# Attention values as stationary weights over 256 queries, with the probabilities scaled by GpSimd before their transposes

## The diff under test

- The exponential's output is scaled in place by GpSimd, tile by tile, with the inverse of its row sums, which VectorE now computes once per tile, right behind the next tile's maximum.
- SyncE's transposes write to buffers that hold 256 queries; the ninth tile of a head is transposed in four parts. The value product follows four tiles behind the scores, once per two tiles, with the values as the stationary operand and 256 columns of probabilities moving. Its output is already channel by query; VectorE copies it to where the output projection reads it. The transposes of outputs are gone.
- There are four buffers of probabilities before the transpose in place of three, and three of 12 x 256 behind it in place of three of 12 x 128.
- The output projection's weights lie where the query latents were, and are loaded by GpSimd behind its scaling of tile 64 (the second tile of head 7), with five of the eleven weight blocks of the next feed-forward layer. The other six follow behind the last score and the last value product.

```diff
--- before.py
+++ after.py
@@ -206,10 +206,10 @@
         self.KT = [self.view(go + 21504 + i * 4096, (2048,), BF16) for i in range(2)]
         self.VH = [self.view(go + 29696 + i * 4096, (16, 128), BF16) for i in range(2)]
         self.QT = [self.view(go + 37888 + i * 3072, (T,), BF16) for i in range(2)]
-        self.QR = [self.view(go + 44032 + i * 3072, (T,), BF16) for i in range(4)]
-        self.PT = [self.view(o, (12, 128), BF16) for o in (wo + 9216, go + 56320, go + 59392)]
-        self.PP = [self.view(o, (T,), BF16) for o in (xb_off, wo + 6 * 4096, go + 62464)]
-        self.OS = self.view(stat_off, (12, 128), BF16)
+        self.QR = [self.view(o, (T,), BF16) for o in (go + 44032, go + 47104, go + 50176, wo + 9216)]
+        self.PT = [self.view(wo + 24576 + i * 6144, (12, 256), BF16) for i in range(3)]
+        self.PP = [self.view(go + 53248 + i * 3072, (T,), BF16) for i in range(4)]
+        self.WO = [self.view(go + 4096 * i, (KC, 256), BF16) for i in range(4)]
 
         self.CKVf = self.view(go + 21504, (2, T), F32)
         self.KRraw = self.view(go + 33792, (T,), F32)
...
@@ -1165,16 +1165,35 @@
         e.wait_ge(*self.krb_done.at(2))
         for i in range(4):
             e.dma_start(out=self.QR[i][64:68, 0:1024], in_=self.dr['onehot']).then_inc(*self.onehot_in[i].up(0, 16))
+        for g in range(72):
+            self.pool_scale(e, g)
+            if g == 64:
+                self.pool_last_heads(e)
+        e.wait_ge(*self.filled.at(('qk', 71)))
+        self.pool_w13(e, 3, 2)
+        e.wait_ge(*self.filled.at(('pv', 7, 4)))
+        for slot in range(6, NSLOT):
+            self.pool_w13(e, 3, slot)
+
+    def pool_last_heads(self, e):
+
+        e.wait_ge(*self.filled.at(('v', 7, 3)))
         for pair in range(4):
-            e.dma_start(out=self.WM[7 + pair], in_=self.dr['w_o'][pair]).then_inc(*self.wj_in[7 + pair].up('w_o', 16))
-
-        e.wait_ge(*self.filled.at(('pv', 7, 8)))
-        e.wait_ge(*self.ot_in[2].at(7))
-        for slot in range(7):
+            e.dma_start(out=self.WO[pair], in_=self.dr['w_o'][pair]).then_inc(*self.wo_in[pair].up('w_o', 16))
+        for slot in (0, 1, 3, 4, 5):
             self.pool_w13(e, 3, slot)
-        for slot in (7, 8, 9, 10):
-            e.wait_ge(*self.filled.at(('y', 4, 2 * (slot - 7) + 1, 2)))
-            self.pool_w13(e, 3, slot)
+
+    def pool_scale(self, e, g):
+
+        h, i = divmod(g, 9)
+        pp = self.PP[g % 4]
+        e.wait_ge(*self.inv_sum.at(g))
+        if i < 8:
+            o = e.tensor_scalar_mul(out=pp, in0=pp, scalar1=self.INVSUM[:, h % 2, i:i + 1])
+        else:
+            for j in range(4):
+                o = e.tensor_scalar_mul(out=pp[:, j * 256:(j + 1) * 256], in0=pp[:, j * 256:(j + 1) * 256], scalar1=self.INVSUM[:, h % 2, 8 + j:9 + j])
+        o.then_inc(*self.p_scaled.up(g))
 
     def pe_mla_rms(self, e, tb, kind, c):
         n = 3 if kind == 'q' else 2
@@ -1403,27 +1422,45 @@
                 o = e.matmul(s[:, j * 256:(j + 1) * 256], lhsT=qr[0:64, qs], rhs=self.KRb[0:64, k0:k0 + 256], start=False, stop=True)
         o.then_inc(*self.filled.up(('qk', g)))
 
-    def pe_values(self, e, h, i):
-
-        g = h * 9 + i
-        pt, vh = self.PT[g % 3], self.VH[h % 2]
-        e.wait_ge(*self.pt_in[g % 3].at(g))
-        if i == 0:
+    LAG = 4
+
+    def unit_tiles(self, h, u):
+
+        pt, o = self.PT[(h * 5 + u) % 3], self.ps[6]
+        if u < 4:
+            return [(o[:, 0:256], [(pt[:, n, :], kt) for n, kt in enumerate(self.KTILES)])]
+        return [(o[:, 256 * s:256 * s + 256], [(pt[:, 2 * s + n, :], 8 + 2 * s + n) for n in range(2)]) for s in range(2)]
+
+    def units_due(self, g):
+
+        h, i = divmod(g - self.LAG, 9)
+        return [(h, i // 2)] if g >= self.LAG and (i % 2 or i == 8) else []
+
+    def pt_sig(self, g):
+
+        h, i = divmod(g, 9)
+        return self.pt_in[(h * 5 + i // 2) % 3 * 2 + i % 2]
+
+    def pe_values(self, e, h, u):
+
+        n = h * 5 + u
+        vh = self.VH[h % 2]
+        for i in ((2 * u, 2 * u + 1) if u < 4 else (8,)):
+            e.wait_ge(*self.pt_sig(h * 9 + i).at(h * 9 + i))
+        if u == 0:
             e.wait_ge(*self.v_done.at((h, 2 if h == 0 else 3)))
-        if g and i % 2 == 0:
-            e.wait_ge(*self.o_done.at((h, i // 2 - 1) if i else (h - 1, 5)))
-        for j in range(1 if i < 8 else 4):
-            o6 = self.ps[6][:, (i % 2 + j) * 128:(i % 2 + j + 1) * 128]
-            kts = self.KTILES if i < 8 else [8 + j // 2 * 2, 9 + j // 2 * 2]
-            for n, kt in enumerate(kts):
-                o = e.matmul(o6, lhsT=pt[:, n + 2 * j, :], rhs=vh[:, kt, :], start=n == 0, stop=n == len(kts) - 1)
-        o.then_inc(*self.filled.up(('pv', h, i)))
+        if n:
+            e.wait_ge(*self.o_done.at(n - 1))
+        for out, tiles in self.unit_tiles(h, u):
+            for k, (p, kt) in enumerate(tiles):
+                o = e.matmul(out, lhsT=vh[:, kt, :], rhs=p, start=k == 0, stop=k == len(tiles) - 1)
+        o.then_inc(*self.filled.up(('pv', h, u)))
 
     def pe_attend(self, e):
         self.banks.freed[7] = (self.ada, 71)
         for n, (kind, x) in enumerate(self.FIRST):
             self.pe_ahead(e, kind, x, 0, n % 8)
-        for g in range(72 + 3):
+        for g in range(72 + self.LAG):
             if g < 72:
                 h, i = divmod(g, 9)
                 if g < 2:
...
@@ -1434,20 +1471,20 @@
                 self.pe_scores(e, h, i)
                 for kind, x, nh in self.ahead(h, i)[:1]:
                     self.pe_ahead(e, kind, x, nh, 7)
-            if g >= 3:
-                self.pe_values(e, *divmod(g - 3, 9))
+            for unit in self.units_due(g):
+                self.pe_values(e, *unit)
             if g < 72:
                 for kind, x, nh in self.ahead(h, i)[1:]:
                     self.pe_ahead(e, kind, x, nh, 7)
         for n, (c, tb) in enumerate(GROUPS):
-            w = self.WM[7 + c // 2]
+            w = self.WO[c // 2]
             b, was = self.banks.take(('y', 4, c, tb), self.resid, (4, c, tb))
             if n >= 5:
                 e.wait_ge(*was)
             if c % 2 == 0 and tb == 0:
-                e.wait_ge(*self.wj_in[7 + c // 2].at('w_o'))
+                e.wait_ge(*self.wo_in[c // 2].at('w_o'))
             if c == 0:
-                e.wait_ge(*self.ot_in[tb].at(7))
+                e.wait_ge(*self.o_done.at(35 + min(2 * tb + 1, 4)))
             for j in range(KC):
                 o = e.matmul(self.ps[b], lhsT=w[:, j, c % 2 * 128:c % 2 * 128 + 128], rhs=self.H[:, j, tb * TB:(tb + 1) * TB],
                              start=j == 0, stop=j == KC - 1)
@@ -1469,11 +1506,11 @@
             h, i = divmod(g, 9)
             for kind, x, nh in self.ahead(h, i)[:1]:
                 self.act_ahead(e, kind, x, nh)
-            pp = self.PP[g % 3]
-            if g >= 3:
-                e.wait_ge(*self.pt_in[g % 3].at(g - 3))
+            pp = self.PP[g % 4]
+            if g >= 4:
+                e.wait_ge(*self.pt_sig(g - 4).at(g - 4))
             if i == 0 and h >= 2:
-                e.wait_ge(*self.inv_sum.at((h - 2, 5)))
+                e.wait_ge(*self.inv_sum.at(h * 9 - 10))
             e.wait_ge(*self.neg_max.at(g))
             if i < 8:
                 o = e.activation(out=pp, in_=self.S[g % 2], func=AF.Exp, bias=self.NEGMAX[:, g % 4, 0:1], accum_out=self.ROWSUM[:, h % 2, i:i + 1])
@@ -1487,28 +1524,26 @@
         for c, tb in GROUPS:
             self.act_group(e, 4, c, tb)
 
-    def dve_outputs(self, e, h, i):
-
-        pairs = {1: [0], 3: [1], 5: [2], 7: [3], 8: [4, 5]}.get(i, [])
-        if not pairs:
-            return
-        p0, p1 = pairs[0] * 2, pairs[-1] * 2 + 2
-        e.wait_ge(*self.exp_done.at(h * 9 + i))
-        e.reciprocal(out=self.INVSUM[:, h % 2, p0:p1], in_=self.ROWSUM[:, h % 2, p0:p1]).then_inc(*self.inv_sum.up((h, pairs[-1])))
-        e.wait_ge(*self.filled.at(('pv', h, i)))
-        for p in pairs:
-            if h and p % 2 == 0:
-                e.wait_ge(*self.ot_in[p // 2].at(h - 1))
-            e.wait_ge(*self.inv_sum.at((h, pairs[-1])))
-            half = p - pairs[0]
-            e.tensor_tensor(out=self.OS[:, 2 * p:2 * p + 2, :], in0=self.ps[6][:, half * 256:half * 256 + 256].rearrange("p (q d) -> p q d", q=2),
-                            in1=self.INVSUM[:, h % 2, 2 * p:2 * p + 2].unsqueeze(2).to_broadcast([128, 2, 128]), op=ALU.mult).then_inc(*self.o_done.up((h, p)))
+    def dve_inverse(self, e, g):
+
+        h, i = divmod(g, 9)
+        cols = slice(i, i + 1) if i < 8 else slice(8, 12)
+        e.wait_ge(*self.exp_done.at(g))
+        if g >= 18:
+            e.wait_ge(*self.p_scaled.at(g - 18))
+        e.reciprocal(out=self.INVSUM[:, h % 2, cols], in_=self.ROWSUM[:, h % 2, cols]).then_inc(*self.inv_sum.up(g))
+
+    def dve_output(self, e, h, u):
+
+        n = 256 if u < 4 else 512
+        e.wait_ge(*self.filled.at(('pv', h, u)))
```

(49 more changed lines are left out.)

## The computation

```python
def block(qs):
    qn, qr = qs
    s = (jnp.einsum('bqhd,bkhd->bhqk', qn, k_nope, preferred_element_type=jnp.float32)
         + jnp.einsum('bqhr,bkr->bhqk', qr, k_rope, preferred_element_type=jnp.float32))
    p = jax.nn.softmax(s * scale, axis=-1).astype(v.dtype)
    return jnp.einsum('bhqk,bkhd->bqhd', p, v)
...
xs = layer_norm(ALPHA * xs + ms[5] * (mla_attend(qn_s, qr_s, kn_s, kr_all, v_s) @ mla_w_o[j]), ln_g[i, 1], ln_b[i, 1])
```

## The kernel as it stood

| what | value |
|---|---|
| median of 3 runs | 2087.62 us (2084.99 to 2087.69) |
| profiled execution | 2085.22 us; span of the profiled core 2083.7 us |
| TensorE busy over the span | 1896.4 us (91%) |
| VectorE busy | 937.7 us (45%) |
| ScalarE busy | 731.4 us (35%) |
| GpSimd busy | 318.7 us (15%) |

### Profiler output for the unedited kernel

The page is one execution under the profiler, slowest core; times in us unless marked ns, Lnnn a source line. Parts: engine busy times, 40 slices in busy tenths (PEclk is TensorE's granted clock), DMA queues, the critical chain, the costliest instruction groups (busy, mean ns, idle before and its releaser), DMA issues.

```text
span 2083.7 us, 30293 instructions; the slowest of 8 cores (2078.9 to 2083.7 us)
## 1 busy us (share of the span) xinstructions
PE 1896.4 (91%) x10796; PEld 893.8 (43%) x10796; DVE 937.7 (45%) x1358; ACT 731.4 (35%) x1118; POOL 318.7 (15%) x371
## 2 busy tenths in 40 slices
PE   2899999988589999999999999988888799999996
PEld 1344444433234444444444444434444434444442
DVE  1222125788776222247411115756666574111157
ACT  1222112234686111123311113456666574111133
POOL 1100024420000100145100024400000000000233
PEclk9899999989799999999999999999999999999998
DMA  9975664740123765623352220536666761422212
GB/s 182 196 121 85 101 104 80 115 75 12 31 37 56 112 101 97 100 58 63 50 91 46 45 42 1 88 76 119 119 109 123 130 98 25 75 48 42 42 41 81
DMA packets 161537, 167.46 MB, mean 80 GB/s; under 512 B 126248, under 2 KB 126956, under 8 KB 161136
## 3 DMA queue, kind: packets, MB, share of 16 engines
q0 software_dynamic: 31424, 119.35, 34.9%
q1 hardware_dynamic: 129968, 46.17, 10.6%
HBM read 245.97 MB, written 8.26 MB: 122 GB/s over the span
## 4 chain that ended last, share of the span: by engine, by line
PE 75%; DVE 9%; issue 6%; DMA 5%; ACT 4%; SPq 0%; POOL 0%; DVEq 0%; ACTq 0%; POOLq 0%
PE ps L699 42%; PE ps L711 21%; DMA big<-w_ada 3%; DVE big L1516 2%; PE ps L822 1%; PE ps L1396 1%; PE ps L360 1%; PE ps L1397 1%; PE ps L862 1%; DVE big L546 1%; PE ps L1452 1%; DMA big<-xT 1%; PE ps L1200 1%; DVE big L544 1%; DVE big L632 1%
## 5 line engine op out<-in xcount | busy, mean ns | idle before, releaser
L699 PE MATMUL ps<-big 128*128 128x512 bf16 x4224 | 921.7, 381 | 2.7 <-DMA big<-w 2.5
L699 PEld LDWEIGHTS ps<-big 128*128 128x128 bf16 x4224 | 413.1, 98 | 500.4 <-issue 10.8
L755 DVE TENSOR_TENSOR big<-ps,big 128x512 bf16<-128x512 f32 x264 | 182.4, 691 | 687.7 <-PE ps L699 672.6
L711 PE MATMUL ps<-big 128*128 128x512 bf16 x2112 | 459.1, 379 | 0.0
L738 ACT ACTIVATE big<-ps 128x512 f32<-128x512 f32 x264 | 157.4, 596 | 701.7 <-PE ps L699 701.6
L711 PEld LDWEIGHTS ps<-big 128*128 128x128 bf16 x2112 | 205.8, 98 | 246.6
L632 DVE SCALAR_TENSOR_TENSOR big<-ps,big 128x512 f32<-128x512 f32 x144 | 107.6, 748 | 223.6 <-PE ps L711 202.4
L683 POOL DMA_DIRECT2D big<-w x88 | 47.3, 545 | 906.7 <-PE ps L699 310.8
L452 ACT ACTIVATE big<-big 128x512 bf16<-128x512 f32 x96 | 67.0, 698 | 238.7 <-DVE big L632 205.5
L559 DVE SCALAR_TENSOR_TENSOR big<-big 128x512 f32<-128x512 f32 x144 | 133.6, 928 | 24.5 <-ACT big L527 11.5
L1516 DVE TENSOR_REDUCE big<-ps 128x1 f32<-128x1536 f32 x64 | 112.4, 1756 | 64.1 <-PE ps L1397 63.8
(11 more groups left out here) (154 smaller groups left out, 1340.5 us busy)
## 6 DMA issues: line engine op xcount, KB each, us to landing
big<-w POOLq DMA_DIRECT2D x88, 512.0 KB, 8.1
big<-w_ada POOLq DMA_DIRECT2D x72, 512.0 KB, 9.3
big<-w POOLq DMA_DIRECT2D x32, 704.0 KB, 7.0
big<-xT SPq DMA_DIRECT2D x6, 1024.0 KB, 16.1
yT<-big SPq DMA_DIRECT2D x24, 256.0 KB, 2.0
big<-cp_w_in POOLq DMA_DIRECT2D x6, 512.0 KB, 12.6
big<-cp_w_out POOLq DMA_DIRECT2D x4, 512.0 KB, 11.6
big<-w_o POOLq DMA_DIRECT2D x4, 512.0 KB, 11.1
```

The source lines that it names most:

```text
L699: o = e.matmul(self.ps[b[m]], lhsT=self.WJ[j % NSLOT][:, m, k, :], rhs=self.H[:, k, sl], start=k == 0, stop=k == KC - 1)
L711: o = e.matmul(self.ps[b], lhsT=self.WC[c][:, j, :], rhs=self.G[:, tb, j, :], start=j == 0, stop=j == NJ - 1)
L755: e.tensor_tensor(out=self.G[:, tb, j, :], in0=self.ps[self.bank[('up', f, j, tb, 1)]], in1=self.TA[self.ta[('up', f, j, tb)]], op=ALU.mul ...
```

## Forecast, written ahead of the run

No attention-stage engine was taken as saturated; the loop of scores, maximum and exponential ends the waits. The terms -11 + 3 + 5 + 2 - 6 = -7 us gave 2080 us, range 2062 to 2106.

## Timing with the edit

The kernel now needs 4.7% more time.

The changed kernel is slower: 2184.6 us against 2087.07 us, a ratio of 1.047 with a 95% interval of 1.0449 to 1.0491. The prediction was 2080 us with a range of 2062 to 2106. The profiled core took 2183.1 us against 2083.7.

A forecast was written before the change was run, and what follows sets the result against it.

The forecast's parts named there:

- This halving: GpSimd's scaling in the attention stage: one input takes about half the time of two-input additions (1.43 us per 512 columns) or less.
- The case named as the strongest risk: GpSimd's scaling of a tile takes 4.3 us against 3.4 us between tiles: 65 us added, about 2150 us.
- the early weight loads: Head 7: nine weight loads hold GpSimd for 9 x 0.55 = 5 us and crowd transposes; 2 us added.
- The gain on TensorE: Attention stage: 14 us less value work, most of 8.9 us of waits gone; 11 of 23 us credited.
- the extra slack: Attention stage: one more tile of slack and a freed queue return 6 of TensorE's 7.6 us of waits for transposes.
- Its waits for VectorE ahead of the value products: Attention stage: TensorE's 8.9 us of waits for VectorE's scaling of outputs should mostly go.
- The path behind the last score: End of the attention stage: four transposes for the ninth tile and the scaling add about 5 us, as nothing follows.

## Review

### Why the prediction was wrong

- **Main cause: GpSimd sets the pace.** The prediction took it that a one-input scaling on GpSimd needs half the time of its two-input additions or less, and that one of up to about 3 us stays hidden behind the extra tile of slack. This halving is the step that failed. A scaling of 1,536 columns measured 4.17 us, while the tiles before the change followed each other every 3.6 us in heads 1 to 6 (195.0 us for 54 tiles) and every 2.9 us in the last head. A head needs eight scalings of 4.17 us and four of 0.92 us, 37.0 us in all; heads 1 to 6 took 32.5 us each before and 39.6 us after. With the weight loads held back, scaling half the columns (2.20 us) took the kernel from a ratio of 1.0379 to 1.0069; a much shorter scaling (0.60 us) reached 1.0044. The difference of 3.35% is 70 us of the 98 that were lost.
- **GpSimd was not slowed by VectorE.** Three scalings that began at 1696.65 us took 12.50 us, 4.17 us each, though VectorE stood still from 1700 us on.
- **The case named as the strongest risk was what happened**, with 4.3 us to a scaling and 65 us of loss. Its mechanism was right. That its 65 us lie so near the 70 is in part luck: with the 3.4 us between tiles that it took and the measured 4.17 us its own sum gives 55 us. No row bore out the halving for one input. A scaling took 2.7 ns a column over its whole duration, and the two-input additions of 512 columns 2.8 ns in f32 and 2.3 with bf16 output. By the Trainium skill, GPSIMD Engine Reference, section 4.1, one-input work on GpSimd is "roughly line-rate"; this trace does not agree: VectorE did the same instruction in 0.62 us, a seventh of the time.
- **Second cause: the early weight loads.** The prediction put 2 us on nine loads of 512 KB in the last head. A transpose issued beside them landed after 33.9 us in place of 3.6, and everything behind it stood still. With the loads behind the last value product and nothing else changed the kernel took 2166.35 us, a ratio of 1.0379 in place of 1.047: 19 us. With the scaling cut to 0.60 us the same move was worth 22 us; against all nine late, the last head grew by 14.4 us with four loads early and by 30.7 us with nine. The term was mis-sized because GpSimd's 0.55 us of issue for each load was priced and the time in which the loads move was not: 3.4 to 3.6 us of the head for each. The Trainium skill, DMA: Bandwidth & Descriptors, section "Issuing engines are not separate DMA queues", says that transfers started by different engines run on the same 16 DMA engines and interleave. The trace agrees that they share them: SyncE's transpose and GpSimd's loads had queues of their own, and the transpose still landed only at 1725.9 us, when all nine loads had landed (by 1725.7 us).
- **The gain on TensorE was mis-sized too.** The prediction counted 14 us less value work: 72 ns for a matmul of 128 columns against 110 ns for one of 256. The 72 ns were busy time divided by count, and each burst of twelve ends with one matmul of 0.22 us that nothing overlaps; the 110 ns were the step inside a stream. Like for like there is little to win: a burst of twelve took 0.83 us before and 1.47 us after, at full clock, so two tiles cost 1.66 us before and 1.47 after. Over the stage the value products kept TensorE busy 59.8 us before and 55.2 us with the scaling cut to 0.60 us and the loads late, 4.6 us less in place of 14. Heads 1 to 6 then took 190.8 us against 192.6 by the medians of eight cores, 2 us less. The rows of a burst and of the group, before and then with the short scaling:

```profile
1503.91 0.83 PE L1419 MATMUL ps<-big 128*128 128x128 bf16 x12
...
1501.48 1.47 PE L1454 MATMUL ps<-big 128*128 128x256 bf16 x12
...
L1454 PE MATMUL ps<-big 128*128 128x256 bf16 x416 | 55.2, 283 | 9.5 <-DMA big<-big 9.5
```

- **What the extra slack was to return did not show.** The prediction took back 6 of the 7.6 us that TensorE waited for transposes. In the kernel of that last row TensorE still waited 9.5 us for them. Its waits for VectorE ahead of the value products, 8.9 us before, are gone from that row, as forecast.
- **The path behind the last score was priced for a fast scaling only.** The prediction added about 5 us there. With the scaling cut to 0.60 us and the loads early, so with no slow scaling and no late weights, the stretch from the ninth tile's maximum to the output projection was 12.9 us against 7.5, 5.4 us more, as forecast; the whole scaling makes it 21.3 us, because the scaling of the last tile waits for the one ahead of it and then takes 3.6 us itself.
- **What the change costs without its two faults.** With the scaling cut to 0.60 us and the loads late 0.44% was left, 9 us, so the parts are 70, 19 and 9 us of the 98. With the whole scaling moved to VectorE and the loads late, the kernel took 1.0039 (1.0005 to 1.0072) of the time before. In that kernel the stretch behind the last head holds a wait of 8.1 us for the output projection's weights, as their loads start only behind the last value product; started in the last head, these four loads gave back 7.0 us there and cost 14.4 us in the head. No kernel here was faster than the one before.
- **The spread of head 0 from core to core is the clock's.** It took 30 to 35 us before the change too: 30.0 us on the four cores whose granted clock was 1.00 from 1400 to 1420 us, 34.9 us on the one at 0.60. With the scaling cut to 0.60 us and the loads late it was 29.8 us on two cores at 1.00 and 34.8 us on three at 0.57 to 0.64, so at the lower level of 1.2 GHz for much of that time. On one of these three TensorE was busy 15 of the 20 us ahead of it, at 1.00. With the whole scaling head 0 took 35.0 to 35.2 us on the four cores at 1.00, so 5 us of it are GpSimd's. Why some cores of a run lost the clock there stays open.

### What to carry to other kernels

Before a step goes to GpSimd for every tile, price it from a row of the same engine without a discount, and compare it with the time between tiles: here 4.17 us against 3.6 cost over 40 us in heads 1 to 6, and between 0.60 and 2.20 us almost nothing changed. Behind the last tile nothing hides it, and a long scaling is paid there (21.3 us against 12.9). Weight loads started early are not free where a short transfer lies on the path: give them a place where no transfer is waited for, and count the time in which they move, not their issue. Whether a few at a time, spread over the tiles, would have passed unnoticed was not tried; four together cost 14.4 us. Compare like with like when an instruction's width changes: burst with burst, not busy time by count with the step inside a stream.

### What was not expected of the hardware

- The same scaling in place, bf16 of 128 x 1,536, took 4157 ns on GpSimd and 620 ns on VectorE. By their rows of 256 columns (922 and 281 ns) a column costs 2.53 and 0.26 ns. The duration on GpSimd was nearly fixed: 4156 ns at least, 4157 at the median and 4522 at most in 64. The Trainium skill, VectorE: DVE Perf Modes, section "What auto-detection actually checks", has an instruction take its fastest mode when all tensors are 16-bit with unit steps and it has a single source, with source and destination in SBUF and even dimensions. The 0.26 ns agree with a fast mode, as VectorE's one-input instructions from 512 f32 columns to bf16 took 540 ns, over 1 ns a column:

```profile
L1191 DVE TENSOR_SCALAR big<-big x32: 279/281/289, 1436.4 to 1656.0; 128x256 bf16<-128x256 bf16 x32
...
L417 DVE TENSOR_SCALAR big<-big 128x512 bf16<-128x512 f32 x12 | 5.8, 540 | 0.8 <-DMA big<-xT 0.8
```
- A DMA issue can hold its queue. Behind the nine loads an issue of a transpose, 1.43 us at the median, took up to 22.2 us on SyncE:

```profile
L1577 SPq DMA_TRANSPOSE big<-big x64: 1414/1432/22172, 1411.0 to 1745.5; - x64
```

- The waits went with a lower clock for TensorE as well. From 1430 to 1620 us, where it waited for GpSimd's scaling, the granted clock was 0.88, against 0.98 before the change and with the scaling cut to 0.60 us. In the stall from 1700 to 1725 us it was 0.50, the level of 1.2 GHz, and the value burst right behind it took 2.72 us; the next one, 5.8 us later, took 1.47 us:

```profile
1726.23 2.72 PE L1456 MATMUL ps<-big 128*128 128x256 bf16 x12 [30.01 <-DMA big<-big]
1732.06 1.47 PE L1456 MATMUL ps<-big 128*128 128x256 bf16 x12
```
